# The scaled keys and rates of an RWKV-7 recurrence: made per pair of heads instead of ahead of the loop

## The diff under test

The GpSimd operations and their buffer `AK` are gone. In front only `kk` is normalised, for all tiles in one VectorE operation, and a small tile `rest_ka = 1 - k_a` is made. Each pair then makes `a * k_a + (1 - k_a)` into its `KB` buffer, the rate `a * kk`, and the scaled key, as three more VectorE operations of 128x256 behind the wait for `ex`.

```diff
--- before.py
+++ after.py
@@ -998,8 +998,9 @@
         self.lo, self.gl = st.rs[:, 24 * T:25 * T], st.rs[:, 25 * T:26 * T]
         self.SG, self.CS, self.KK, self.BV = (k.new(n, n8) for n in ("sig_w", "cum", "kk", "b_vec"))
         self.on, self.edge, self.fac = k.new("ones_row", C), k.new("mid", 2 * DT * NC), k.new("carry", DT)
+        self.rest_ka = k.new("rest_k_a", DT)
         behind = k.top
-        self.SQ, self.AK = k.new("squares", n8), k.new("a_scaled", n8)
+        self.SQ = k.new("squares", n8)
         k.top = behind
         self.pairs = [Pair(k, 0), Pair(k, 1)]
         k.top = behind
@@ -1059,16 +1060,9 @@
         act.activation(self.SQ[:, :], self.SQ[:, :], ACT.Ln).then_inc(*m.up("rwkv_act"))
         act.wait_ge(*m.prev("rwkv_act"))
         act.activation(self.SQ[:, :], self.SQ[:, :], ACT.Exp, scale=-0.5).then_inc(*m.up("rwkv_act", "rwkv.kk_inv"))
-        act.wait_ge(*m.at(f"rwkv.prepared{DT - 1}"))
+        act.wait_ge(*m.at("rwkv.prepared"))
         act.activation(self.fac[:, :], self.edge[:, :].rearrange("p (w t c) -> p w t c", w=2, c=2)[:, 1, :, 0], ACT.Exp,
                        scale=-KAPPA).then_inc(*m.up("rwkv_act", "rwkv.fac"))
-
-    def pool_prepare(self):
-        k, m, pool = self.k, self.k.m, self.k.pool
-        pool.wait_ge(*m.at(f"rwkv.bv{DT - 1}"))
-        pool.tensor_scalar(self.AK[:, :], self.BV[:, :], -1.0, None, ALU.add).then_inc(*m.up("rwkv_pool"))
-        pool.wait_ge(*m.prev("rwkv_pool"))
-        pool.tensor_tensor(tiles(self.AK[:, :], T), tiles(self.AK[:, :], T), cols(k.vv("k_a"), T), ALU.mult).then_inc(*m.up("rwkv_pool", "rwkv.ak"))
 
     def dve_prepare(self):
         k, m, dve = self.k, self.k.m, self.k.dve
@@ -1077,6 +1071,7 @@
             dve.wait_ge(*m.prev("rwkv_dve"))
         after(k, dve, "shifted", "ssd.end_in")
         dve.tensor_tensor(tiles(self.KK[:, :], T), tiles(self.Kr, T), cols(k.vv("k_k"), T), ALU.mult).then_inc(*m.up("rwkv_dve", "rwkv.kk_raw"))
+        dve.tensor_scalar(self.rest_ka[:, :], k.vv("k_a"), -1.0, 1.0, ALU.mult, ALU.add).then_inc(*m.up("rwkv_dve"))
         q3 = tiles(self.CS[:, :], C)
         in_turn(self.dve_scans(range(4, DT)))
         chain()
@@ -1091,13 +1086,8 @@
         chain()
         e3 = self.edge[:, :].rearrange("p (w t c) -> p w t c", w=2, c=2)
         dve.tensor_tensor(e3[:, 1, :, 0], q3.rearrange("p (t c) n -> p t c n", c=2)[:, :, 0, C - 1], e3[:, 0, :, 1], ALU.add).then_inc(*m.up("rwkv_dve"))
-        after(k, dve, "rwkv.kk_inv", "rwkv.ak")
-        for t in range(DT):
-            kk, bv, kr = (tile_of(a, t) for a in (self.KK, self.BV, self.Kr))
-            dve.tensor_tensor(kk, kk, tile_of(self.SQ, t), ALU.mult).then_inc(*m.up("rwkv_dve"))
-            dve.scalar_tensor_tensor(kr, tile_of(self.AK, t), 1.0, kr, ALU.add, ALU.mult)
-            chain()
-            dve.tensor_tensor(bv, bv, kk, ALU.mult).then_inc(*m.up("rwkv_dve", f"rwkv.prepared{t}"))
+        after(k, dve, "rwkv.kk_inv", "rwkv.bv7")
+        dve.tensor_tensor(self.KK[:, :], self.KK[:, :], self.SQ[:, :], ALU.mult).then_inc(*m.up("rwkv_dve", "rwkv.prepared"))
 
 
 
@@ -1233,6 +1223,11 @@
             dve.wait_ge(*m.prev("rwkv_dve"))
             dve.tensor_tensor(DE, cs, tile_of(self.SG, q), ALU.subtract).then_inc(*m.up("rwkv_dve", f"rw{q}.de_in"))
             dve.wait_ge(*m.at(f"rw{q}.ex"))
+            dve.tensor_scalar(KB[:, 0:T], bv, k.vv("k_a", q, 1), self.rest_ka[:, q:q + 1], ALU.mult, ALU.add)
+            dve.tensor_tensor(bv, bv, kk, ALU.mult).then_inc(*m.up("rwkv_dve"))
+            dve.wait_ge(*m.prev("rwkv_dve"))
+            dve.tensor_tensor(kr, kr, KB[:, 0:T], ALU.mult).then_inc(*m.up("rwkv_dve"))
+            dve.wait_ge(*m.prev("rwkv_dve"))
             dve.tensor_tensor(KB[:, 0:T], kr, EX, ALU.mult)
             dve.tensor_tensor(KB[:, T:2 * T], bv, EX, ALU.mult)
             dve.wait_ge(*m.at(f"rw{q}.er"))
@@ -2783,7 +2778,6 @@
 
 
 def pool_program(k, s):
-    s["rwkv"].pool_prepare()
     s["rwkv"].pool_loop()
     s["conv"].pool()
```

## What the kernel has to compute

```python
a = jax.nn.sigmoid(a0 + a_lo @ a2)
kk = (k * k_k).astype(F32).reshape(hs)
kk = kk * lax.rsqrt(jnp.maximum(jnp.sum(kk * kk, axis=-1, keepdims=True), 1e-24))
k = k * (1 + (a - 1) * k_a)
rh, kh, vh, ah = [t.astype(F32).reshape(hs) for t in (r, k, v, a)]
y = _rwkv7_scan(rh, decay.reshape(hs), kh, vh, -kk, kk * ah)
...
bonus = jnp.sum(rh * kh * r_k, axis=-1, keepdims=True) * vh
```

## Where the time went without the edit

| | before |
|---|---|
| median of 3 runs | 2623.32 us (2617.95 to 2626.47) |
| profiled execution | 2619.04 us, span 2617.6 us |
| PE, DVE, ACT, POOL busy | 92%, 56%, 44%, 3% |
| mean granted TensorE clock | 0.963 |

### Profiler output for the unedited kernel

How to read it: one execution, slowest core, us unless ns; L and a number is a source line. 1 busy time by engine, 2 the same in 40 slices (tenths; PEclk the granted TensorE clock), 3 DMA queues, 4 the chain that set the end, 5 groups by cost and what they waited for, 6 DMA issues and landing times.

```text
span 2617.6 us, 39225 instructions
## 1 busy us (share of the span) xinstructions
PE 2411.5 (92%) x16572; PEld 2144.7 (82%) x16572; DVE 1457.9 (56%) x2496; ACT 1147.0 (44%) x2160; POOL 78.4 (3%) x56
## 2 busy tenths in 40 slices
PE   8987999989899897998997997899999899998999
PEld 8976888789799895998996844687787689988999
DVE  7766444455565555546656997533433543346665
ACT  5552222346455554545544244332232333345554
POOL 0012222000000000000000000000000000000000
PEclk9998999999899997999998997999999999999999
DMA  6423545434254541433543200122321232124444
GB/s 251 151 81 106 179 176 180 174 145 163 84 189 158 180 166 47 162 133 131 185 144 103 97 32 1 65 97 69 116 92 67 92 145 81 65 97 161 162 164 143
DMA packets 49311, 329.38 MB, mean 126 GB/s; under 512 B 5360, under 2 KB 6512, under 8 KB 15344
## 3 DMA queue, kind: packets, MB, share of 16 engines
q1 hardware_dynamic: 46944, 320.19, 34.2%
q10 hardware_dynamic: 2192, 6.69, 0.7%
HBM read 325.80 MB, written 1.05 MB: 125 GB/s over the span
## 4 chain that ended last, share of the span: by engine, by line
PE 82%; DVE 11%; ACT 5%; issue 1%; DMA 0%; SPq 0%; ACTq 0%; DVEq 0%
PE psum L366 64%; DVE conv L2302 3%; PE psum L1497 2%; PE psum L924 2%; PE psum L1152 2%; DVE piece_lo L354 2%; PE psum L1141 2%; PE psum L1149 1%; ACT piece_hi L332 1%; PE psum L2421 1%; DVE rstd L1585 1%; DVE norm_tiles L1595 1%; PE psum L1488 1%; PE psum L1696 1%; PE psum L930 1%
## 5 line engine op out<-in xcount | busy, mean ns | idle before, releaser
L354 DVE TENSOR_TENSOR piece_lo<-ring,piece_hi 128x512 fp32r<-128x512 f32 (+1 forms) x1100 | 712.4, 652 | 828.3 <-ACT piece_hi L332 814.5
L332 ACT ACTIVATE piece_hi<-ring 128x512 fp32r<-128x512 f32 (+1 forms) x1100 | 653.8, 599 | 941.7 <-PE psum L366 931.7
L366 PE MATMUL psum<-modulated_hi,piece_hi 128*128 128x512 f32 (+1 forms) x1152 | 401.3, 348 | 38.6 <-DVE modulated_lo L1621 26.5
L366 PE MATMUL psum<-x_hi,piece_hi 128*128 128x256 f32 x1392 | 399.3, 287 | 27.4 <-DVE piece_lo L354 14.0
L366 PE MATMUL psum<-modulated_lo,piece_hi 128*128 128x512 f32 (+1 forms) x1152 | 397.3, 345 | 0.0
L366 PE MATMUL psum<-modulated_hi,piece_lo 128*128 128x512 f32 (+1 forms) x1152 | 396.3, 344 | 0.0
L366 PE MATMUL psum<-x_lo,piece_hi 128*128 128x256 f32 x1392 | 395.2, 284 | 0.0
L366 PE MATMUL psum<-x_hi,piece_lo 128*128 128x256 f32 x1392 | 395.1, 284 | 0.0
L366 PEld LDWEIGHTS psum<-x_hi,piece_hi 128*128 128x128 f32 x1392 | 268.5, 193 | 32.7 <-DVE piece_lo L354 16.4
L366 PEld LDWEIGHTS psum<-modulated_hi,piece_hi 128*128 128x128 f32 x1152 | 220.3, 191 | 72.3 <-issue 40.7
L366 PEld LDWEIGHTS psum<-x_lo,piece_hi 128*128 128x128 f32 x1392 | 268.5, 193 | 0.7 <-issue 0.5
(11 more groups left out here) (400 smaller groups left out, 3789.3 us busy)
## 6 DMA issues: line engine op xcount, KB each, us to landing
ring<-in_w_ada SPq DMA_DIRECT2D x48, 1024.0 KB, 4.8
ring<-in_w SPq DMA_DIRECT2D x44, 1024.0 KB, 4.8
ring<-in_gu SPq DMA_DIRECT2D x44, 1024.0 KB, 4.8
ring<-in_w_ret SPq DMA_DIRECT2D x24, 1024.0 KB, 4.8
ring<-in_w_in SPq DMA_DIRECT2D x23, 1024.0 KB, 4.8
ring<-in_w SPq DMA_DIRECT2D x32, 704.0 KB, 4.1
ring<-in_down SPq DMA_DIRECT2D x32, 704.0 KB, 4.0
ring<-in_w_kv SPq DMA_DIRECT2D x16, 1024.0 KB, 4.8
```

The lines of the kernel that those rows point to most:

```text
L332: act.activation(k.piece_hi[p % PIECES][:, 0:hi - lo], k.ring[s % RING][:, lo:hi], ACT.Copy).then_inc(*m.up("piece_hi"))
L354: dve.tensor_tensor(k.piece_lo[p % PIECES][:, 0:hi - lo], k.ring[s % RING][:, lo:hi], k.piece_hi[p % PIECES][:, 0:hi - lo].bitcast(F32), A ...
L366: ins = pe.matmul(out, l, r, start=start and q == 0, stop=stop and q == 2)
```

## Measured

Change in run time: +0.42%.

| | before | after |
|---|---|---|
| median of 15 runs, us | 2619.98 (2617.52 to 2627.25) | 2632.67 (2626.86 to 2636.61) |
| ratio, 95% interval | | 1.0042 (1.0033 to 1.0052) |
| profiled execution, us | 2619.04, span 2617.6 | 2634.39, span 2632.9 |
| mean granted clock | 0.963 | 0.959 |

A forecast was written before the change was run, and what follows sets the result against it. TensorE was taken to bound the loop as a whole, but VectorE the two places changed. 8.4 us added in the loop less 6.6 us saved in front made 1.8 us slower: 2625 us, range 2617 to 2634.

The forecast's parts named there:

- within 0.3%: Whole kernel: measured time changes by no more than 0.3%, chance 0.76, against 0.08 for faster and 0.16 for slower.
- VectorE was the limit at both places: Ahead of the loop TensorE idles 18.7 us during VectorE's work; before later pairs it waits for `a_r`, 6.4 us over seven.
- The front: 6.6 us of saving: Ahead of the loop: one multiplication replacing 24 small operations saves about 5.9 us, faster `cum` subtractions another 0.7 us.
- The reading that these subtractions had been held up by GpSimd's multiplication: In front: eight `cum` subtractions took 5.8 us, about 3.1 too many, beside GpSimd's 3.6 us multiplication; without it, 0.7 us saved.
- The delay in the loop: Before `k_b` in each of eight pairs: three more VectorE operations show as 1.05 us each, 8.4 us in all.
- the rival on the fast side: Loop: the other pair's ScalarE and VectorE steps make stalls good, only half of 8.4 us shows, 2621 us; no separate chance.
- the slow case: Loop: granted clock falls behind several of the longer stalls, 1.5 us each, giving up to 2635 us; no separate chance.

## Looking back

### Why the prediction held in its direction and missed in size

The forecast was 2625 us, in a range of 2617 to 2634, with a chance of 0.76 for a change within 0.3%. The kernel did become slower, but by 0.42%, and by 12.7 us where 1.8 were forecast. That 2632.7 us still lies in the range is in part luck: the forecast started from 2623.3 us, the median of three runs of the kernel before, and the median of fifteen is 2620.0.

**The main cause.** The change puts three VectorE operations between TensorE and the first matmuls of every pair. TensorE's idle time there grows by 1.03 to 1.25 us, to 1.5 to 2.5 us, and behind most of these idle times the granted clock falls from 2.4 to 1.2 GHz for a while. The loop grew by 16.4 us (287.1 to 303.5, mean of two traces each). Of these, 7.7 us are the longer idle times of pairs 1 to 7. Falls behind the starts of pairs 1 to 7 are another 7.9 us: the distances between them were 8.7 us longer in sum than in the version in which added matmuls kept TensorE busy and none fell, and the kernel before had 0.8 us of this, one fall of 1.6 us in two traces. The last 0.8 us are the lower level behind pair 0's start, which lasted longer: pair 1 starts 1.8 us later relative to pair 0, and its longer idle time is 1.03 us of this. The front gave back 6.1 us. That makes 10.3 of the 12.7 us.

**That VectorE was the limit at both places** was right. With the loop's operations put into the kernel before, and nothing else, it took 2640.6 us, more than the 2632.7 of the full change, and its front took 29.9 us instead of 23.0, so the front does pay. With the operations of pairs 2 to 7 moved to steps in which their lane leaves VectorE free, the kernel took 2619.9 us, as before: it was the place of the work that cost, not its amount.

**The front: 6.6 us of saving were forecast, without the extra operations of pair 0.** Measured are 6.1 us with them. These cost 1.2 us (3.5 us from pair 0's `decay` to its matmuls, 2.2 before), so the saving was 7.3 us. The 0.7 us more are no merit of the forecast. Against the first trace of before they come from TensorE's sums of squares, 5.4 us instead of 6.4, at a granted clock of 0.68 instead of 0.57; against the second from the subtractions of `cum`, which took 6.2 us there. The reading that these subtractions had been held up by GpSimd's multiplication held: 5.8 and 6.2 us in the two traces before, 2.77 us in both traces without the GpSimd work. The Trainium skill, "SBUF — State Buffer", section "Who interferes with whom", states that a VectorE instruction with two SBUF inputs contends with a GpSimd instruction that reads SBUF; by that rule these subtractions, both of whose inputs lie in SBUF, contend with the multiplication, and the traces agree: one of the eight took 3.49 us in the first trace of before, the median 0.41.

**The delay in the loop: 8.4 us for eight pairs were forecast, at 1.05 us each.** Measured are 1.2 us at pair 0 and 7.7 us of longer idle at the other seven, 1.03 to 1.25 us each: 8.9 us, so this term was right. Nothing was made good by the other lane's work running on meanwhile, the rival on the fast side: TensorE waits in program order, and the distances from pair to pair grew by at least as much as the waits.

**The step that failed is the clock.** The one fall in the trace of before had been seen, several more were named as the slow case, and they were priced at 1.5 us each; one costs 1.6 us, a long one about 3. But the prediction put them at nothing in its sum of 8.4 - 6.6 = 1.8 us, and into a tail of up to 2635 us, beyond its own range. They are the usual case: four or five of seven starts fell in each of two traces. The clock took some 8.7 us, 7.9 of them behind pairs 1 to 7; with these 7.9 us the sum would have been 9.7 us, and the chance of "within 0.3%" would not have stood at 0.76. That the falls come from idleness and not from VectorE's work is shown by the changed kernel with three useless matmuls, 1.3 us together, ahead of each wait of pairs 1 to 7: no fall there in its trace, and 2624.2 us instead of 2632.7.

The Trainium skill, "TensorE: Matmul & The Clock Gate", section "A second HAM failure mode: psum-queue depth-cycling", tells of a kernel where frequent short idles between groups of matmuls make the clock go back and forth between its two levels. By that rule a loop that stalls at every pair loses more than the stalls; the traces agree, with some 7.9 us beyond the 7.7 us of longer idle time at pairs 1 to 7.

**What stays open.** Front and loop leave 2.4 us of the 12.7. The traces themselves differ by 14.3 us (means of two each), 4.0 of them in parts whose instructions did not change. Over seven traces the part ahead of the recurrence varies by 3.3 us and the part behind it by 8.7 us, and whether the change shifts them systematically was not shown. Nor is it known why the lower level lasts longer behind pair 0's start, and why a given idle time is followed by a fall in one execution and not in the next.

### What to carry to other kernels

Before putting work in front of a wait of TensorE, look at how long it already idles there: beyond its own length, a longer idle can cost time at the lower clock right behind it, and if the stall comes once per iteration, so can the fall. Such a term belongs in the sum as soon as one fall behind a like stall shows in the trace of before. Small operations whose inputs are ready early can go into a step in which the in-order engine has nothing due; here, from pair 2 on, the same work then cost nothing.

### What the runs showed that was not expected

- Over the six traces without added matmuls, at the starts of pairs 1 to 7, idle times of 1.45 us were followed by a fall in one of five cases, of 1.48 us in none of three, of 1.73 us in two of six (both at pair 3), of 2.1 us in four of six, and of 2.48 us or more in seven of seven. In mid-pair 0 the clock fell once more in one trace of the changed kernel (0.57 from 217.01 to 220.44 us), behind an idle time of 0.69 us. Whether a fall comes depends on more than the length of the idle time just before it.
- Useless work on the busiest engine made the kernel faster: with 21 more matmuls the changed kernel took 8.5 us less.
- The same fall can have two sizes. From pair 5 to pair 6 it was 37.2 us in one trace of the changed kernel and 38.5 in the other, 35.6 where the clock held: 1.6 and 2.9 us.
